# Gathering an expert's rows by a scaled f32 selection and turning them on TensorE, with a freed 4 KB of each partition for a quarter of a down chunk, and the last scatter signalled by quarter

## The chip, the cores and the metric

The kernel runs on one core of a Trainium2 chip. The metric is the device time of one execution in microseconds (us). Engines are named as in the profile: PE is TensorE's matmul stream (PEld its weight loads), DVE is VectorE, ACT is ScalarE, POOL is GpSimd, and SP (SyncE) only issues DMAs here. On PE a matmul has a stationary operand, loaded as weights, and a moving one that streams past it; a tile of 128 x 512 f32 that streams past 128 x 64 weights shows as `128*64 128x512 f32` in the trace.

## What is computed

A decoder block on 256 tokens of 1024 features: token mixing by two recurrences, cross-attention into 256 memory tokens, and a mixture of 32 experts of which each token takes its best four. Everything is f32. The change lies in the mixture and in the final norm.

```python
def moe(h, w_router, b_router, w_gate_up, b_gate_up, w_down, b_down):
    logits = (h2 @ w_router + b_router).astype(jnp.float32)
    top_v, top_i = lax.top_k(logits, TOP_K)
    gates = jax.nn.softmax(top_v, axis=-1).astype(h.dtype)
...
    def expert_block(args):
        xb, e = args
        gu = xb @ w_gate_up[e] + b_gate_up[e]
        gate, up = gu[:, :D_EXPERT], gu[:, D_EXPERT:]
        gate = jnp.minimum(gate, SWIGLU_LIMIT)
        up = jnp.clip(up, -SWIGLU_LIMIT, SWIGLU_LIMIT)
        act = (up + 1.0) * gate * jax.nn.sigmoid(SWIGLU_ALPHA * gate)
        return act @ w_down[e] + b_down[e]
...
    x = x + moe(rmsnorm(x, norm_moe_w[l]), w_router[l], ...)
    return rmsnorm(x, norm_final_w)
```

## The kernel before

**Stages.** Up to about 279 us the kernel does the mixing, the cross-attention and the routing; then come the 32 experts, one after the other, up to about 1173 us; then the final norm and the stores. An expert's block is 64 rows of tokens (`ROWS`); where more than 64 tokens chose an expert, it takes a second block.

**Weights.** An expert has 12.58 MB of weights in six chunks of 2 MB: k 0 to 3 are gate and up, k 4 and 5 are down. They are streamed through a ring of 11 slots of 128 partitions x 4096 f32 columns. A load is written (e, k). SP issues all of them in one fixed order (`L490`; in the loop two chunks at once, a couple, `L474`). Before the loop SP brings the first 11 chunks in pieces, each behind a wait for whatever held the slot's memory in the earlier stages (the activations of the attention, the router's panels). From then on each load waits until PE has used the chunk that its slot held (`chunk_used`). The first loads go in halves: for (1,5), (2,3), (2,4) and (3,4) the first half waits for half of the chunk before to be used (`half_used`); the chunk before (2,3) is (0,4). PE waits for a load's arrival on the semaphore `chunk_in` of its slot. Five experts are written out ahead (`HEAD`), 24 run in a loop of three experts by eight turns, and three are written out behind it.

**One expert on PE.** Gate-up: eight tiles of 128 input features, each as two matmuls of gate and two of up (`pair_of_inner`, `L1180`), on top of a bias that was put into the PSUM banks with the matmuls of `bias_of`. Then the scatter of the expert before (`L1210`) adds its weighted rows onto the tokens' sums in the four banks `bank_y`, the combination matrix of this expert is turned (`L1287`), the activation is turned (`flip_act`, `L1296`), and the down matmuls follow (`pair`, `L1171`). Between these stands the gather of the rows of the next expert.

**The gather.** The normed tokens h2 (without their root mean square, `weigh_rows`) stand in `r_t` as three bf16 parts, `h2_parts`. In the lead, the part of the program ahead of the first expert, ScalarE cuts them (`cut`) and VectorE subtracts (`rest`), in five pieces of three parts; `left_over` in `region10` holds what is still to be cut. `gather` multiplies, for each of eight feature tiles, three parts and two token halves, 128 tokens x 128 features as weights with a bf16 selection `sel` of 128 tokens x 64 rows: 48 small matmuls (`L1225`; in the lead `L1194`), which leave the rows already turned, features on the partitions. The root mean square of the rows comes by another selection, `scaled_sel` in f32 that holds it in place of the ones, times a matrix of ones (`scales`, `L1201`). VectorE copies the result to `row_scales` and multiplies (`scale_xb`, `L2308`) into `xbT`, the stationary operand of gate-up. VectorE makes both selections for each expert (`select`, `select_scaled`; `L2271`, `L2274`).

**The lead.** Per token half the router's result gives the ranking (`rank`), from it the two selections; PE gathers the first half's rows while it waits for the second half's router, then tiles 0 to 3 of the second half, behind a filler (`keep_warm`) and the scales. After VectorE's multiplication the first gate-up starts; tiles 4 to 7 of the second half come between the first and the second gate-up chunk.

**The end.** The final expert's gather and scales are issued too (they fill a fixed place of the program). Then the last scatter adds the last rows, and signals `scattered` after each token half. ScalarE squares the four quarters (token half, feature half) from `bank_y` and adds up; VectorE multiplies by the norm's weights (`weigh_out`); ScalarE takes a first root of each half, VectorE refines it (`final_rms`), and the four quarters are scaled and stored.

## Time and profile before

| | |
|---|---|
| median of 3 runs | 1183.34 us (1183.27 to 1184.69) |
| the profiled execution | 1185.5 us, its span 1183.7 us |
| PE busy | 1133.4 us, 96% of the span |
| DVE / ACT / POOL busy | 381.9 / 181.8 / 21.6 us |
| DMA | 444.24 MB, mean 375 GB/s over the span |
| chain that ended last | PE 65%, DMA 31%, SP's queue 2%, DVE 1% |
| costliest group on PE | gate-up, `L1180` x2048, 464.2 us |
| its idle time before | 36.3 us, 36.2 of it for loads of gate and up |

The span is what the profiler records between the first and the last instruction; the execution's own time is 1.8 us longer. A 96% busy PE does not yet mean that PE sets the time: its share is a mean over stages, and the chain that ended last has 31% of DMA in it. In the timeline a row is a run of instructions of one line: start, time from its first start to its last end, engine, line, operation, output and input, their number, and in brackets how long the engine was idle before and what ended that.

### The profile page before, as it was taken

How to read it: one execution, taken by the hardware profiler on the slowest of the kernel's cores; microseconds unless marked ns; L12 is line 12 of the kernel's file. 1: busy time of each engine (PE TensorE's matmuls, PEld its weight loads, DVE VectorE, ACT ScalarE, POOL GpSimd, SP SyncE). 2: the span in 40 equal slices, each digit the busy share in tenths (PEclk: the TensorE clock that was granted, in tenths of full speed). 3: DMA queues.
4: the chain of work that ended last, by engine and by line, in shares of the span. 5: the costliest groups of instructions: out<-in, count | busy, mean ns of one | idle time of the engine just before them, and what ended most of it. 6: DMA issues, size and time to landing. Idle time of an engine off the chain costs nothing.

```text
span 1183.7 us, 18704 instructions
## 1 busy us (share of the span) xinstructions
PE 1133.4 (96%) x7502; PEld 573.7 (48%) x7503; DVE 381.9 (32%) x891; ACT 181.8 (15%) x395; POOL 21.6 (2%) x65
## 2 busy tenths in 40 slices
PE   8999999999999999999999999999999999999996
PEld 7989889855443433344333333333333333333342
DVE  5888878455221111222211111111111111111112
ACT  4611521343100000000000000000000000000002
POOL 3000010000000000000000000000000000000000
PEclk9999999999999999999999999999999999999999
DMA  9954204989999999999999999999999999999995
GB/s 314 373 176 144 73 10 153 345 330 393 420 427 429 435 430 428 434 431 430 437 427 433 434 427 435 432 429 436 429 433 435 426 435 431 430 435 424 424 425 221
DMA packets 41353, 444.24 MB, mean 375 GB/s; under 512 B 4270, under 2 KB 5656, under 8 KB 24540
## 3 DMA queue, kind: packets, MB, share of 16 engines
q1 hardware_dynamic: 39868, 440.45, 88.8%
q0 software_dynamic: 480, 1.85, 0.6%
q10 hardware_dynamic: 960, 1.31, 0.4%
q8 instruction: 32, 0.52, 0.2%
q14 instruction: 13, 0.11, 0.0%
HBM read 442.55 MB, written 1.05 MB: 375 GB/s over the span
## 4 chain that ended last, share of the span: by engine, by line
PE 65%; DMA 31%; SPq 2%; DVE 1%; ACT 0%; issue 0%; DVEq 0%; ACTq 0%
DMA ring<-in_w_gate_up 30%; PE bank L1180 22%; PE bank L1171 13%; PE bank L736 7%; PE bank L732 4%; PE bank L1210 4%; PE bank L1225 3%; DMA ring<-in_w_in 1%; PE bank L715 1%; PE bank L1107 1%; PE bank L1296 1%; PE bank L1201 1%; SPq L490 1%; PE bank L1287 1%; PE bank L913 1%; PE bank L1019 1%
## 5 line engine op out<-in xcount | busy, mean ns | idle before, releaser
L1180 PE MATMUL bank<-ring,region 128*64 128x512 f32 x2048 | 464.2, 608 | 36.3 <-DMA ring<-in_w_gate_up 36.2
L1180 PEld LDWEIGHTS bank<-ring,region 128*64 128x64 f32 x2048 | 147.0, 140 | 333.9 <-issue 268.4
L1171 PE MATMUL bank<-ring,region 128*64 128x512 f32 x1024 | 226.8, 595 | 0.3 <-ACT region L1419 0.3
L2328 DVE TENSOR_SCALAR region<-bank 128x512 f32<-128x512 f32 x32 | 22.1, 692 | 574.2 <-PE bank L1180 574.2
L1171 PEld LDWEIGHTS bank<-ring,region 128*64 128x64 f32 x1024 | 71.1, 137 | 130.1 <-issue 127.2
L1419 ACT ACTIVATE region<-bank 128x256 f32<-128x256 f32 (+1 forms) x130 | 53.3, 437 | 366.9 <-PE bank L1171 251.1
L1419 ACT ACTIVATE bank<-region 128x512 f32<-128x512 f32 x32 | 19.2, 601 | 452.9 <-DVE region L2328 452.9
L736 PE MATMUL bank<-ring 128*128 128x256 f32 x392 | 86.6, 380 | 0.0
L736 PEld LDWEIGHTS bank<-ring 128*128 128x128 f32 x392 | 73.8, 190 | 10.9 <-issue 0.7
L1210 PE MATMUL bank<-region 64*128 64x512 f32 x264 | 65.6, 615 | 0.1
L1225 PEld LDWEIGHTS bank<-region,r_levels 128*128 128x128 bf16 x1536 | 61.2, 117 | 1.6 <-issue 1.6
L1225 PE MATMUL bank<-region,r_levels 128*128 128x64 bf16 x1536 | 61.4, 197 | 0.0
L732 PE MATMUL bank<-ring 128*128 128x128 f32 x448 | 50.9, 276 | 0.0
L732 PEld LDWEIGHTS bank<-ring 128*128 128x128 f32 x448 | 50.5, 192 | 0.4 <-issue 0.2
L1210 PEld LDWEIGHTS bank<-region 64*128 64x128 f32 x264 | 22.7, 186 | 41.7 <-issue 41.5
L1419 ACT ACTIVATE ring<-bank 128x256 f32<-128x256 f32 (+4 forms) x68 | 27.0, 420 | 96.0 <-PE bank L732 30.7
L2331 DVE TENSOR_SCALAR region<-bank 128x512 f32<-128x512 f32 x32 | 22.1, 692 | 31.9 <-PE bank L1180 31.9
L2471 DVE COPY stat<-bank 128x64 f32<-128x64 f32 x31 | 7.0, 225 | 58.4 <-PE bank L1201 58.4
L2271 DVE TENSOR_SCALAR region<-region 128x64 bf16 (+1 forms) x64 | 13.5, 252 | 37.3 <-issue 37.2
L1419 ACT ACTIVATE r_levels<-ring 128x512 bf16<-128x512 f32 (+4 forms) x30 | 17.5, 584 | 40.8 <-DVE ring L2168 17.5
L1296 PE MATMUL bank<-ident,region 128*128 128x128 f32 x128 | 23.2, 303 | 0.0
L2308 DVE TENSOR_TENSOR region<-bank,stat 128x512 f32<-128x512 f32 (+1 forms) x33 | 22.3, 675 | 2.3 <-PE bank L1194 1.2
(318 smaller groups left out, 772.3 us busy)
## 6 DMA issues: line engine op xcount, KB each, us to landing
ring<-in_w_gate_up SPq DMA_DIRECT2D x48, 4096.0 KB, 30.2
ring<-in_w_down SPq DMA_DIRECT2D x24, 4096.0 KB, 36.9
ring<-in_w_gate_up SPq DMA_DIRECT2D x26, 2048.0 KB, 14.8
ring<-in_w_down SPq DMA_DIRECT2D x10, 2048.0 KB, 13.5
ring<-in_w_in SPq DMA_DIRECT2D x6, 2048.0 KB, 19.2
ring<-in_w_gate_up SPq DMA_DIRECT2D x11, 1024.0 KB, 35.2
ring<-in_w_xkv SPq DMA_DIRECT2D x4, 2048.0 KB, 11.2
ring<-in_w_down SPq DMA_DIRECT2D x7, 1024.0 KB, 8.7
```

The source lines that it names most:

```text
L732: last = pe.matmul(bk[:, i * P:(i + 1) * P], right[:, k, i * P:(i + 1) * P], left[:, k, :], start=(first and i == 0 and k == 0), stop=(k = ...
L736: last = pe.matmul(bk[:, 0:T], left[:, k, :], right[:, k, :], start=(first and k == 0), stop=(k == 3), skip_group_check=True)
L1171: last = pe.matmul(bk[half * ROWS:(half + 1) * ROWS, :], lhs, w[:, half * 512:(half + 1) * 512], start=start, stop=stop, skip_group_check= ...
L1180: last = pe.matmul(rows, lhs, columns[:, half], start=start, stop=stop, skip_group_check=True)
L1210: last = pe.matmul(bank_y[t][half][:, :], combT[rows, t * P:(t + 1) * P], yb[rows, :], start=False, stop=False, skip_group_check=True)
L1225: last = pe.matmul(bank_a[:, k * ROWS:(k + 1) * ROWS], h2_parts[:, i, t, rows_of(k)], sel[:, t, :], start=(i == 0 and t == 0), stop=(i == ...
L1296: last = pe.matmul(bk[:, i * P:(i + 1) * P], src, ident[:, :], start=True, stop=True, is_transpose=True, skip_group_check=True)
L1419: return nc.scalar.activation(out_, in_, func, **kw)
L2271: return v.tensor_scalar(sel[:, t, :], rows, rank_m[:, t, e], None, ALU.is_equal)
L2308: v.tensor_tensor(xbT[:, lo:hi, :], src, row_scales.unsqueeze(1).broadcast_to([P, hi - lo, ROWS]), ALU.mult).then_inc(signal, 1)
L2328: v.tensor_scalar(g_t, bank_g[:, :], LIMIT, None, ALU.min).then_inc(sem["g_clamped"], 1)
L2331: v.tensor_scalar(u_t, bank_u[:, :], LIMIT, -LIMIT, ALU.min, ALU.max).then_inc(sem["u_clamped"], 1)
```

## The change

The three bf16 parts go. h2 stays in f32 in the first 2048 columns of `r_t`, and the third 1024 columns are free: `spare`. `gather(t)` now has the scaled selection (128 tokens x 64 rows) as weights and streams 512 features at a time past it, so two matmuls for a token half and four in all give 64 rows by 1024 features, the feature halves on the two partition halves of `bank_a`. Since the root mean square is in the selection, `sel`, `scales`, `row_scales`, the multiplication and the filler `keep_warm` go. The rows now have tokens on the partitions, so ScalarE copies them out of `bank_a`, reading every fourth column (`take_rows`), PE turns them by four transposes (`turn_rows`, `L1198` of the new file), and VectorE copies them into `xbT` (`take_turned`).

On the loads: the first 1024 columns of chunk (1,5), 512 KB, go to `spare`, behind the third square of the attention's norm (`x1_squared`) and ahead of chunk (1,1); the first half of (1,5) in the ring shrinks accordingly. Columns 3072 to 3583 of (1,4) are loaded behind `x2_squared` 3, its last 512 after the lead's transposes.

```diff
-IN_PARTS = {(E - 1, CHUNKS - 2): 4, (E - 1, CHUNKS - 1): 2, (1, 2): 2, (1, 3): 3, (1, 4): 3}
+IN_PARTS = {(E - 1, CHUNKS - 2): 4, (E - 1, CHUNKS - 1): 2, (1, 2): 2, (1, 3): 3, (1, 4): 4}
-CUTS = 3
+SPARE = (1, CHUNKS - 1)
...
-        act_t = u_t
+        act_t, rows_t = u_t, g_t
...
-        h2_parts = r_t[:, :].bitcast(BF16).rearrange("p (i t n) -> p i t n", i=3, t=NT)
+        h2 = tm(r_t)
+        spare = r_t[:, 2 * D:3 * D]
```

SP's loads:

```diff
+            sp.wait_ge(sem["x1_squared"], NT)
+            sp.dma_start(spare, source(*SPARE)[:, 0:D]).then_inc(sem["spare_in"], 16)
             wait_full(sp, "xo01")
             load_chunk(1, 1)
+            sp.wait_ge(sem["x2_squared"], 3)
+            load_cols(1, 4, 3 * D, SLOT - HALF)
...
-            sp.wait_ge(sem["cut_ready"], CUTS * len(PIECES))
-            load_cols(1, 4, 3 * D, SLOT)
+            sp.wait_ge(sem["lead_turned"], 2)
+            load_cols(1, 4, SLOT - HALF, SLOT)
...
-                    load_cols(e, k, 0, SLOT // 2)
+                    load_cols(e, k, D if (e, k) == SPARE else 0, SLOT // 2)
```

PE's helpers, and the lead:

```diff
+            def gather(t):
+                for half in range(2):
+                    last = pe.matmul(bank_a[half * ROWS:(half + 1) * ROWS, :], scaled_sel[:, t, :], h2[:, t, half * HALF:(half + 1) * HALF],
+                                     start=(t == 0), stop=(t == NT - 1), skip_group_check=True)
                 return last
+            def turn_rows(src, bk, tiles):
+                for a in tiles:
+                    last = pe.matmul(bk[:, a * P:(a + 1) * P], src[:, a * P:(a + 1) * P], ident[:, :], start=True, stop=True,
+                                     is_transpose=True, skip_group_check=True)
                 return last
...
-                    if signal is not None:
-                        last.then_inc(signal, 1)
+                        if signal is not None:
+                            last.then_inc(signal, 1)
...
-            pe.wait_ge(sem["cut_ready"], 2 * CUTS)
-            gather_half(range(KT), 0)
+            pe.wait_ge(sem["xw_ready"], 2)
+            gather(0)
...
-            bias_of(bank_u, D)
+            bias_of(bank_g, 0)
...
-            keep_warm()
-            scales([0])
-            pe.wait_ge(sem["sel_ready"], 1)
-            pe.wait_ge(sem["cut_ready"], 3 * CUTS)
-            gather_half(range(KT // 2), 1)
             pe.wait_ge(sem["scaled_ready"], 1)
-            scales([1]).then_inc(sem["rs_psum"], 1)
+            pe.wait_ge(sem["xw_ready"], len(PIECES))
+            gather(1).then_inc(sem["lead_rows"], 1)
...
-            pe.wait_ge(sem["rs_ready"], 1)
-            bias_of(bank_g, 0)
+            pe.wait_ge(sem["lead_taken"], 1)
+            turn_rows(lead_rows_t, bank_u, range(0, 2)).then_inc(sem["lead_turned"], 1)
+            pe.wait_ge(sem["lead_taken"], 2)
+            turn_rows(lead_rows_t, bank_a, range(2, 4)).then_inc(sem["lead_turned"], 1)
```

One expert on PE (`final` is the last one, `lead` the first):

```diff
+                def next_rows():
+                    pe.wait_ge(sem["scaled_ready"], pe.snap(w1 + 1))
+                    for t in range(NT):
+                        last = gather(t)
+                    last.then_inc(sem["rows_psum"], 1)
+                def turn_next_rows():
+                    pe.wait_ge(sem["rows_taken"], w1)
+                    turn_rows(rows_t, bank_a, range(4)).then_inc(sem["xb_psum"], 1)
...
-                        if final and k < 2:
-                            next_rows(k)
-                        if lead and k == 0:
-                            pe.wait_ge(sem["cut_ready"], len(PIECES) * CUTS)
-                            gather_half(range(KT // 2, KT), 1).then_inc(sem["xb_psum"], 1)
+                        if final and k == 0:
+                            next_rows()
                         if lead and k == 1:
+                            bias_of(bank_u, D, False)
...
+                    if not final:
+                        next_rows()
                     scatter_and_combine()
                     if not final:
-                        next_rows(0)
+                        turn_next_rows()
...
-                    if not final:
-                        next_rows(1)
-                        pe.wait_ge(sem["actT_rest"], w1)
-                        pe.wait_ge(sem["scaled_ready"], pe.snap(w1 + 1))
-                        scales().then_inc(sem["xb_psum"], 1)
...
+                            if in_spare and (j, a) == (DOWN_CHUNKS - 1, 0):
+                                pe.wait_ge(sem["spare_in"], 16)
+                                w = spare
...
                     if final:
-                        pe.wait_ge(sem["scaled_ready"], pe.snap(w1 + 1))
-                        scales().then_inc(sem["xb_psum"], 1)
+                        turn_next_rows()
```

ScalarE, in the lead and in one expert:

```diff
-            def cut(piece, i):
...
-                fn(h2_parts[:, i, t, first:last], left_over[:, first:last], ACT.Copy).then_inc(sem["cut_ready"], 1)
...
+            def take_rows(dst, tiles):
+                c = slice(tiles.start * P, tiles.stop * P)
+                return fn(dst[:, c].rearrange("p (a i) -> p a i", i=P),
+                          bank_a[:, :].rearrange("p (i a) -> p a i", a=ROWS_PER)[:, tiles], ACT.Copy)
+            act.wait_ge(sem["lead_rows"], 1)
+            for a in (0, 2):
+                take_rows(lead_rows_t, slice(a, a + 2)).then_inc(sem["lead_taken"], 1)
...
+                act.wait_ge(sem["rows_psum"], w1)
+                act.wait_ge(sem["sig_ready"], w1)
+                act.wait_ge(sem["u_clamped"], act.snap(2 * w1))
+                take_rows(rows_t, slice(0, ROWS_PER)).then_inc(sem["rows_taken"], 1)
                 act.wait_ge(sem["comb_psum"], w1)
```

ScalarE behind the last expert:

```diff
+            squared_quarters = [(0, 0), (0, 1), (1, 1), (1, 0)]
+            def half_root(t, squares_of):
+                act.wait_ge(sem["parts_ready"], t + 1)
+                fn(roots[:, t:t + 1], squares_of, ACT.Sqrt, bias=parts_of_mean[:, t:t + 1]).then_inc(sem["roots_ready"], 1)
             act.wait_ge(sem["scattered"], 1)
-            out_squares(0, 0)
-            act.wait_ge(sem["weighed"], 1)
-            out_squares(0, 1)
+            out_squares(0)
             act.wait_ge(sem["scattered"], 2)
-            out_squares(1, 0)
-            out_squares(1, 1)
+            out_squares(1)
+            act.wait_ge(sem["scattered"], 4)
+            out_squares(2)
+            act.wait_ge(sem["out_squared"], 2)
+            half_root(0, ssq[:, 5:6])
+            act.wait_ge(sem["weighed"], 2)
+            out_squares(3)
             act.wait_ge(sem["out_squared"], 2 * NT)
+            half_root(1, ssq[:, 6:7])
             act.wait_ge(sem["weighed"], 3)
```

VectorE, in the lead and behind the last expert (in one expert `take_turned` takes the place of the multiplication):

```diff
-            def select_half(t, e, rows):
-                return v.tensor_scalar(sel[:, t, :], rows, rank_m[:, t, e], None, ALU.is_equal)
...
-            def scale_xb(lo, hi, signal):
...
+            def take_turned(bk, first, last, signal):
+                src = bk[:, first * P:last * P].rearrange("p (a h r) -> p h a r", h=2, r=ROWS)
+                v.tensor_copy(xbT.rearrange("p (h a) r -> p h a r", h=2)[:, :, first:last, :], src).then_inc(signal, 1)
...
-            def rest(piece, i):
...
-            dve.wait_ge(sem["rs_psum"], 1)
-            v.tensor_copy(row_scales, bank_g[:, 0:ROWS]).then_inc(sem["rs_ready"], 1)
-            dve.wait_ge(sem["rs_ready"], 1)
-            scale_xb(0, KT // 2, sem["xb_ready"])
-            rest(4, 1)
+            dve.wait_ge(sem["lead_turned"], 1)
+            take_turned(bank_u, 0, 2, sem["xb_ready"])
...
-            dve.wait_ge(sem["xb_psum"], 1)
-            scale_xb(KT // 2, KT, sem["xb_rest"])
+            dve.wait_ge(sem["lead_turned"], 2)
+            take_turned(bank_a, 2, 4, sem["xb_rest"])
...
+            dve.wait_ge(sem["out_squared"], 1)
+            v.tensor_scalar(parts_of_mean[:, 0:1], ssq[:, 4:5], EPS, None, ALU.add).then_inc(sem["parts_ready"], 1)
+            weigh_out(0, 0)
+            dve.wait_ge(sem["scattered"], 3)
+            weigh_out(1, 0)
+            dve.wait_ge(sem["out_squared"], 3)
+            v.tensor_scalar(parts_of_mean[:, 1:2], ssq[:, 7:8], EPS, None, ALU.add).then_inc(sem["parts_ready"], 1)
             weigh_out(0, 1)
```

**What stands in a row on PE in the lead,** from the second half's ranking to the first gate-up. `region` and `r_levels` as inputs of `L1194` are `h2_parts` and `sel`. Before:

```order
L1188 MATMUL bank<-region,ident 128x256 [waits iota_ready]
L1201 MATMUL bank<-scaled_sel,region 128x64
L1194 MATMUL bank<-region,r_levels 128x64 [waits cut_ready,sel_ready]
L1194 MATMUL bank<-region,r_levels 128x64 x11
L1201 MATMUL bank<-scaled_sel,region 128x64 [waits scaled_ready]
L1255 MATMUL bank<-ident,region 1x32 [waits nb_ready]
L1256 MATMUL bank<-region 1x32
L1257 MATMUL bank<-region 32x1
L1180 MATMUL bank<-region 64x512 [waits rs_ready]
L1180 MATMUL bank<-region 64x512
...
L1180 MATMUL bank<-ring,region 64x512 [waits chunk_in0,xb_ready]
```

After (`r_levels` in `L1191` is h2 in f32, `ring` in `L1198` the copied rows):

```order
L1191 MATMUL bank<-r_levels,scaled_sel 64x512 [waits xw_ready,scaled_ready,iota_ready]
L1191 MATMUL bank<-r_levels,scaled_sel 64x512
L1235 MATMUL bank<-ident,region 1x32 [waits nb_ready]
L1236 MATMUL bank<-region 1x32
L1237 MATMUL bank<-region 32x1
L1198 MATMUL bank<-ident,ring 128x128 [waits lead_taken]
L1198 MATMUL bank<-ident,ring 128x128
L1198 MATMUL bank<-ident,ring 128x128 [waits lead_taken]
L1198 MATMUL bank<-ident,ring 128x128
...
L1182 MATMUL bank<-ring,region 64x512 [waits chunk_in0,xb_ready]
```

Two gather matmuls stand for the filler, twelve bf16 matmuls and the two scales; the gate's bias has gone ahead, the up's behind the second chunk; and the first gate-up is now preceded by two pairs of transposes that wait for ScalarE.

**One expert on PE,** from the scatter of the expert before to the first down matmul. Before:

```order
L1210 MATMUL bank<-region 128x512 [waits yb_ready]
...
L1287 MATMUL bank<-ident,region 128x128 [waits selg_ready]
...
L1225 MATMUL bank<-region,r_levels 128x64 [waits sel_ready]
L1225 MATMUL bank<-region,r_levels 128x64 x23
L1296 MATMUL bank<-ident,region 128x128 [waits act_rest,act_ready]
L1296 MATMUL bank<-ident,region 128x128 x3
L1225 MATMUL bank<-region,r_levels 128x64 [waits sel_ready]
L1225 MATMUL bank<-region,r_levels 128x64 x23
L1201 MATMUL bank<-scaled_sel,region 128x64 [waits scaled_ready,actT_rest]
...
L1171 MATMUL bank<-ring,region 64x512 [waits chunk_in10,actT_ready,comb_ready]
```

After, in expert 1, whose last rows show the quarter in `spare`:

```order
L1191 MATMUL bank<-r_levels,scaled_sel 64x512 [waits scaled_ready]
L1191 MATMUL bank<-r_levels,scaled_sel 64x512 x3
L1208 MATMUL bank<-region 128x512 [waits yb_ready]
L1208 MATMUL bank<-region 128x512 x3
...
L1277 MATMUL bank<-ident,region 128x128
L1198 MATMUL bank<-ident,region 128x128 [waits rows_taken]
L1198 MATMUL bank<-ident,region 128x128 x3
L1286 MATMUL bank<-ident,region 128x128 [waits act_rest,act_ready]
...
L1173 MATMUL bank<-ring,region 64x512 [waits chunk_in10,actT_ready,comb_ready]
...
L1173 MATMUL bank<-r_levels,region 64x512 [waits spare_in,chunk_in0]
```

The gather stands ahead of the scatter, its transposes behind the combination matrix, and between the activation's transposes (`L1296`, now `L1286`) and the down matmuls (`L1171`, now `L1173`) nothing is left.

**SP's loads around the lead.** Before:

```order
L490 DMA ring<-in_w_gate_up 128x1024 [waits bank_full0]
L490 DMA ring<-in_w_gate_up 128x4096 [waits bank_full2]
L490 DMA ring<-in_w_down 128x1024 [waits seeded]
L490 DMA ring<-in_w_gate_up 128x2048 [waits panel_half]
L490 DMA ring<-in_w_gate_up 128x2048 [waits bank_full7]
L490 DMA ring<-in_w_gate_up 128x2048 [waits xw_ready]
L490 DMA ring<-in_w_down 128x2048 [waits seeded,bank_full1]
L490 DMA ring<-in_w_down 128x1024 [waits cut_ready]
L544 TENSOR_LOAD region [waits table_ready]
...
L490 DMA ring<-in_w_down 128x2048 [waits half_used]
```

After:

```order
L488 DMA ring<-in_w_gate_up 128x1024 [waits bank_full0]
L521 DMA r_levels<-in_w_down 128x1024 [waits x1_squared]
L488 DMA ring<-in_w_gate_up 128x4096 [waits bank_full2]
L488 DMA ring<-in_w_down 128x512 [waits x2_squared]
L488 DMA ring<-in_w_down 128x1024 [waits seeded]
L488 DMA ring<-in_w_gate_up 128x2048 [waits panel_half]
L488 DMA ring<-in_w_gate_up 128x2048 [waits bank_full7]
L488 DMA ring<-in_w_gate_up 128x2048 [waits xw_ready]
L488 DMA ring<-in_w_down 128x2048 [waits seeded,bank_full1]
L488 DMA ring<-in_w_down 128x512 [waits lead_turned]
...
L488 DMA ring<-in_w_down 128x1024 [waits half_used]
```

A load into `spare` and 512 columns of (1,4) stand ahead of pieces that they did not precede, and the last 512 columns of (1,4) wait for the transposes instead of the last cut.

## Rows read from the trace of the kernel before

**Rows 1.** Chain of waits, two experts: start us, us, what ran.

```profile
332.48 14.19 PE bank L1180 x68
...
358.59 14.19 PE bank L1180 x68
```

**Rows 2.** Timeline of PE: gate-up after waits for loads, loop and end.

```profile
576.08 7.09 PE L1180 MATMUL bank<-ring,region 128*64 128x512 f32 x32 [1.21 <-DMA ring<-in_w_gate_up]
...
605.22 8.78 PE L1180 MATMUL bank<-ring,region 128*64 128x512 f32 x32 [2.62 <-DMA ring<-in_w_gate_up]
...
1130.17 2.80 PE L1180 MATMUL bank<-ring,region 128*64 128x512 f32 x12 [0.44 <-DMA ring<-in_w_gate_up]
...
1160.38 1.08 PE L1180 MATMUL bank<-ring,region 128*64 128x512 f32 x4 [0.42 <-DMA ring<-in_w_gate_up]
```

**Rows 3.** Stretches: us, busy us (x) PE PEld DVE ACT POOL, PEclk, DMA share, GB/s.

```profile
258.00:264.00 6.00, 6.00 (x27) 3.54 (x26) 3.58 (x9) 1.59 (x3) 0.00 (x0) 1.00 0.23 85
268.00:272.00 4.00, 4.00 (x22) 3.50 (x21) 3.06 (x13) 3.21 (x9) 0.00 (x0) 1.00 0.68 238
302.00:306.00 4.00, 4.00 (x22) 1.32 (x20) 0.39 (x2) 0.00 (x0) 0.00 (x0) 1.00 0.95 367
600.00:1090.00 490.00, 457.10 (x2800) 180.03 (x2797) 90.38 (x238) 37.61 (x84) 0.00 (x0) 0.97 1.00 432
606.00:608.00 2.00, 2.00 (x8) 0.61 (x6) 0.00 (x0) 0.00 (x0) 0.00 (x0) 0.50 1.10 475
```

**Rows 4.** Loads issued at 262.94, 269.51, 294.49, 301.26, 313.74 us; last column: us to landing.

```profile
ring<-in_w_gate_up SPq DMA_DIRECT2D x1, 2048.0 KB, 8.5
...
ring<-in_w_down SPq DMA_DIRECT2D x1, 512.0 KB, 3.5
...
ring<-in_w_gate_up SPq DMA_DIRECT2D x1, 2048.0 KB, 11.4
...
ring<-in_w_gate_up SPq DMA_DIRECT2D x1, 1024.0 KB, 7.1
...
ring<-in_w_gate_up SPq DMA_DIRECT2D x1, 2048.0 KB, 11.9
```

**Rows 5.** Timeline of DVE and PE in the lead, up to the first gate-up.

```profile
276.88 0.25 DVE L2271 TENSOR_SCALAR region<-region 128x64 bf16<-128x64 f32 x1
277.05 0.31 DVE L2274 TENSOR_SCALAR scaled_sel<-region,rstd 128x64 f32<-128x64 f32 x1
...
278.31 0.42 DVE L2308 TENSOR_TENSOR region<-bank,stat 128x256 f32<-128x256 f32 x1
...
278.79 1.08 PE L1180 MATMUL bank<-ring,region 128*64 128x512 f32 x4
```

**Rows 6.** Timeline of ACT and PE at the end.

```profile
1164.64 0.94 ACT L1419 ACTIVATE region<-bank 128x256 f32<-128x256 f32 x3 [0.51 <-PE bank L1287]
...
1173.22 1.13 PE L1210 MATMUL bank<-region 64*128 64x512 f32 x4
...
1174.39 0.60 ACT L1419 ACTIVATE r_levels<-bank 128x512 f32<-128x512 f32 x1 [1.23 <-PE bank L1210]
...
1177.34 0.48 ACT L1419 ACTIVATE stat<-stat 128x1 f32<-128x1 f32 x2 [0.31 <-DVE ring L2486]
```

**Rows 7.** Timeline of PE, one expert of the loop behind its gate-up.

```profile
585.02 0.44 PE L1287 MATMUL bank<-ident,region 128*128 128x128 f32 x2
585.29 0.96 PE L1225 MATMUL bank<-region,r_levels 128*128 128x64 bf16 x24
586.09 0.72 PE L1296 MATMUL bank<-ident,region 128*128 128x128 f32 x4
586.65 0.95 PE L1225 MATMUL bank<-region,r_levels 128*128 128x64 bf16 x24
...
588.00 7.09 PE L1171 MATMUL bank<-ring,region 128*64 128x512 f32 x32
```

**Rows 8.** DMA queues from 300 to 480 us: packets, MB, share of 16 engines.

```profile
q8 instruction: 10, 0.16, 0.4%
```

117 lines of the change are left out of this document (20 added, 97 removed).

## The prediction

> **What bounds the kernel now.** I read the chain of waits first. In the expert loop it is a chain of matmuls only: the same 68 gate-up matmuls start at 332.48 and at 358.59 us, so one expert costs TensorE 26.11 us [rows 1]. From 565 us on the chain runs through the ring's loads instead, so I went to TensorE's timeline: the second half of the gate-up work starts at 576.08 and 605.22, 29.14 us apart, each time after a wait for a load [rows 2]. The stretches give the same from the other side: 432 GB/s and a DMA share of 1.00 from 600 to 1090 us [rows 3]. An expert's 12.58 MB at 432 GB/s are 29.1 us. So the loop is bound by DMA, TensorE has 3 us to spare in each expert, and TensorE's head start of 26.11 against 29.14 is only the ring (11 chunks, filled ahead) running empty. What counts is therefore when the stream of loads becomes gapless, how much it still has to bring, and what follows the last load.
>
> The last two experts are the exception. TensorE waits 0.44 us at 1130.17, works 30 us without a gap and waits 0.42 us at 1160.38 for the last gate-up tile [rows 2]: there TensorE and DMA are within 0.4 us of each other, and a longer expert is hidden no further.
>
> The stream's start needs a closer look. DMA does 85 GB/s from 258 to 264 us, 238 from 268 to 272 and 367 from 302 to 306 [rows 3]. The last dip lies where the reload of chunk (2,3) waits for TensorE to use half of chunk (0,4). The load ahead of it lands at 294.49 + 11.4 = 305.9, this half at 301.26 + 7.1 = 308.4 [rows 4]: 2.5 us apart, and its 1.05 MB take 2.43 at 432 GB/s. A load counts as landed when the last of its 16 engines is done. So the other engines ran dry for a moment, the slowest one did not: before, this release is just early enough.
>
> **The lead, until the first gate-up.** Removed on VectorE and ScalarE are fifteen cuts to bf16 and ten subtractions. They ran beside TensorE, which has no idle time until 272 us (the stretch 268 to 272 is 4.00 of 4.00 us busy, [rows 3]), so taking them away moves the router's result by nothing. After the second half's ranking the chain is new. Of the two selections the scaled one alone is left and starts where the first stood, at 276.88; it takes 0.31 [rows 5], to 277.19. The f32 gather of the second token half is four matmul records on an idle array, 1.08 us for the first gate-up's four [rows 5]: 278.3 with its hand-over of 0.06. ScalarE copies 256 columns, 0.38 (the three copies of 0.94 us in [rows 6] are 0.31 apart); two transposes take 0.44 [rows 7]; VectorE takes 256 columns in 0.42 [rows 5]. With a hand-over of 0.05 each the first gate-up starts at 279.8 instead of 278.79: **+1.0 us** (+0.7 if each copy costs only its spacing, +1.4 if ScalarE's read across every fourth column costs double; no row shows that read). The gather of the first token half stands where 24 bf16 matmuls stood, in a wait for the router, and costs nothing there; if the router came sooner it would cost up to 1.08.
>
> **One expert on TensorE.** Removed: 24 gather matmuls, 585.29 to 586.09, 0.80; again 24 and the four records of the scales, 586.65 to 588.00, 1.35 [rows 7]; together 2.15. Added: eight f32 records at the gate-up's 7.09 / 32 = 0.22 each [rows 2], 1.77, and four transposes like the activation's four, 586.09 to 586.65, 0.56 [rows 7]; together 2.33. The copy of the gathered rows by ScalarE runs behind scatter and combine and is done before its transposes. What goes is the cover: the second gather stood between turning the activation and the down matmuls. Now these wait for ScalarE's copy of 0.38, of which the other two transposes hide 0.28, and for two hand-overs: about +0.3 (0 to +0.5). Sum **+0.5 us** an expert, 26.6 against 29.14: hidden in the loop. In the last two experts it eats the 0.42 us of [rows 2], at no cost if it stays at 0.48; the final expert's two gathers become one of equal length. Bounds there 0 to +0.2.
>
> **The loads.** Moved early: 512 KB of a down chunk into the freed columns, issued in the idle stretch 258 to 264; 256 KB of (1,4), and 512 KB of it sooner, in the stretch 268 to 272. Their waits (third square, first two seeds) are in SP's queue ahead of the loads of (1,2) to (1,5), but ScalarE has less ahead of them, so nothing is held. The first two, 0.79 MB, are 1.82 us less for the stream afterwards: the load at 305.9 could land at 304.1 and the half of (2,3) at 306.5. It cannot, because its release is later: lead +1.0, expert 0 +0.4 (its 0.5 less rounding; the 12 late gather matmuls go, the up bias comes in) make the issue 301.26 + 1.4 = 302.7. An empty queue lands 2048 KB in 8.5 us and 512 KB in 3.5 [rows 4]; less 4.86 and 1.21 of transfer that is 3.6 and 2.3 before the bytes count. So the half lands at 302.7 + (2.3 to 3.6) + 2.43 = 307.4 to 308.7, against 308.4. I take the middle for a size between the two rows: **-0.35 us** (-1.0 to +0.3). The prefetch is mostly spent on the longer lead.
>
> **Shorter code.** From 300 to 480 us ten packets of 16 KB of instructions go over the same engines [rows 8]; the stretch from 480 to 1090 us lists no such queue. One packet takes one engine 16 KB at 27 GB/s (a sixteenth of 432), 0.6 us. What the slowest engine lost follows from two landings: chunk (3,0) at 313.74 + 11.9 = 325.6 [rows 4], and the couple whose landing ends the wait at 576.08 [rows 2]. Between them lie 11 chunks and 20 couples, 107.0 MB, 247.6 us at 432 GB/s; it took 250.4, so 2.8 lost. An expert's matmul records fall from 166 to 126 (48 of the gather and 4 of the scales become 8 and 4), so a quarter of the packets goes: **-0.65 us** (0 if the slowest engine is hit as often, -1.4 if half as often).
> The Trainium skill's "Runtime: NRT & Kernel Launch", Terms, says that an engine's instruction memory is refilled in 16 KiB blocks; the packets here agree (ten, 0.16 MB). By itself it gives no price.
>
> **The end.** In the final expert ScalarE gets the 0.6 us copy of the next rows behind its table load, ahead of the copies at 1164.64 [rows 6]: **+0.1** (0 to +0.3). The quarter signals bring little: the first scatter's four records end 1.13 us after 1173.22, at 1174.35, and ScalarE starts its square at 1174.39 [rows 6]; the two quarters of a token half run side by side on two row halves of the array, and the first ends no sooner alone. The roots wait 0.31 us for the third weighing [rows 6], which is now done before; the squares no longer wait for the first weighing either, but the last square now waits for the second. I take **-0.25** (-0.5 to 0).
>
> **Sum.** -0.35 - 0.65 + 0 + 0.1 - 0.25 = -1.15 us. The profiled execution took 1185.5 us (span 1183.7), 2.2 above the median of the runs, so it would become 1184.35; off the median of 1183.34 that is **1182.2 us**, 0.1% less. This kernel's measurement can tell about 0.2%, 2.4 us.
>
> **Rival 1: the prefetch comes through.** If an issued load's first bytes arrive sooner than 2.3 us, or the lead is not longer, the 1.82 us stay: with 0.65 and 0.5 of the tail -3.0, 1180.4. For it: the dips of [rows 3] are real idle time. Against: the release at 301.26 has under a microsecond of slack [rows 4].
>
> **Rival 2: the lead at half clock, slower.** TensorE loses the matmul that kept it busy in the lead and now waits there for ScalarE and VectorE in turn. After 2.62 us of waiting at 605.22 the same 32 records took 8.78 us instead of 7.09 [rows 2], and from 606 to 608 the granted clock was 0.50, 1.2 GHz [rows 3]. That at the first gate-up delays every release by 1.7: 308.4 becomes 309.1 to 310.4, +1.35 instead of -0.35, in all +0.55, or +1.2 if the code saves nothing: 1183.9 to 1184.5; if the clock stays low over a second chunk, another 1.7, up to 1186.2. It decides from a wait like the one of 2.62 us; one of 1.21 left the clock at full [rows 2], and the lead's single waits are 0.4 to 0.7, so I hold it unlikely.
> The Trainium skill's "TensorE: Matmul & The Clock Gate", Part 1, says that the half clock is the default and only activity lifts it, which speaks against this lead; the row at 605.22 agrees that idling costs it.
>
> **Rival 3: a wait that no row shows** (the turned second half taken late behind VectorE's table arithmetic, or the down matmuls waiting over a microsecond in the last two experts): +1 to +3, 1184.5 to 1186.
>
> **Chances.** Forecast 0.58 (0.50 within 0.2%, 0.08 faster by the ends of its terms); rival 1 0.20 (0.16 faster, 0.04 within); rival 2 0.14 (0.09 within, 0.05 slower); rival 3 0.08 (0.03 within, 0.05 slower). So faster 0.24, same 0.66, slower 0.10. The forecast's own terms run from about -2.8 to +0.7. The range takes in rival 1 with half of what the code could still add to it (1180.0) and rival 3 to its middle (1185.3), and leaves out the rest of both and the end of rival 2, 2 in 10 with what is unforeseen.
>
> **What would show it.** In the changed profile: first gate-up at 279.8; chunk (0,4)'s half used near 302.7; experts 26.6 us apart at first; seven or eight 16 KB packets instead of ten; a DMA dip before 305 us deeper than 367 GB/s; no change in when ScalarE's first square follows the last scatter; roots 0.3 sooner. I am wrong if the first gate-up is not later, if the loop stops being 29.14 us an expert, or if TensorE waits over 0.5 us before the down matmuls.

## The result and the profile after

The changed kernel takes 1186.84 us (median of 22 runs, 1185.39 to 1189.79), the kernel before 1184.65 us in the same comparison (22 runs, 1183.21 to 1188.39): a ratio of 1.0019 with a 95% interval of 1.0012 to 1.0026, **2.2 us slower**. A second measurement beside other kernels gave 1.0015 (1.0006 to 1.0024). 1182.2 us was forecast, and the range ended at 1185.3. The forecast was taken off 1183.34 us, the median of the kernel before over three runs; over 22 it is 1184.65. So of the 4.6 us between forecast and result 3.3 are the change's: -1.15 was said and +2.2 came.

The two profiled executions hide this: both spans are 1183.7 us. SP's requests show why. The third load of the ring, (0,2), went out at 219.03 us before and at 217.67 after, and the 1.36 us between them are already there at the start, ahead of everything that the change touches. So times of the two executions are compared here as counted from that load: to the end of the span it is 964.7 us before and 966.0 after, +1.3. What is left to +2.2 this pair does not show: executions of the changed kernel differ by up to 4.4 us, and the profiled one was the fastest of them.

The page of the changed kernel, its engines, its chain and the down matmuls (busy, mean ns | idle before, what ended it):

```profile
PE 1129.7 (95%) x6180; PEld 556.6 (47%) x6181; DVE 355.5 (30%) x784; ACT 193.7 (16%) x414; POOL 22.1 (2%) x65
...
PE 68%; DMA 28%; issue 1%; SPq 1%; ACT 1%; DVE 1%; ACTq 0%; DVEq 0%
...
L1173 PE MATMUL bank<-ring,region 128*64 128x512 f32 x1020 | 226.1, 595 | 11.2 <-ACT region L1407 7.0
```

TensorE has less work than before (1129.7 against 1133.4 us), and yet the down matmuls, which waited 0.3 us in the whole kernel before, now wait 11.2. The chain of waits shows one such wait, in the seventh expert (start us, us, what):

```profile
456.62 0.44 PE bank L1198 x4
457.05 0.25 PE bank L1286 x2
457.31 0.02 issue
457.33 0.39 ACT region L1407
457.72 0.23 issue
457.95 7.09 PE bank L1173 x32
```

Before, a gather and the scales stood between the activation's transposes and the down matmuls [rows 7]. Now nothing does, and ScalarE's copy of 0.39 us lies bare on TensorE's chain. From the first down matmul of expert 0 to that of expert 6 it was 455.98 - 299.29 = 156.69 us before, 26.1 an expert, and is 457.95 - 298.85 = 159.10, **26.5 an expert**. That is still far below the 29.14 us of an expert's loads. What it does to the loads stands in SP's timeline, at the request for the couple (8,0) and (8,1), which waits until expert 6 has used its down chunks (first before, then after), and in what became of this request (last column: us from issue to landing, same order):

```profile
463.11 0.33 SPq L474 DMA_DIRECT2D ring<-in_w_gate_up  x1
...
465.07 0.33 SPq L472 DMA_DIRECT2D ring<-in_w_gate_up  x1
```

```profile
ring<-in_w_gate_up SPq DMA_DIRECT2D x1, 4096.0 KB, 15.7
...
ring<-in_w_gate_up SPq DMA_DIRECT2D x1, 4096.0 KB, 12.5
```

Counted from load (0,2) the request came 244.08 us later before and 247.40 after, +3.32: 0.9 from the lead and the first expert, up to the release of half of (0,4), and six experts of 0.4. Before, its last byte landed 15.7 us after the request; after, 12.5. I read the difference as some 3 us of earlier loads that were still queued on the slowest DMA engine before, and nothing of the kind after. The stretches around it, before and then after (columns as in [rows 3]):

```profile
464.00:468.00 4.00, 4.00 (x20) 1.30 (x18) 0.00 (x0) 0.00 (x0) 0.00 (x0) 1.00 1.06 451
...
464.00:468.00 4.00, 4.00 (x24) 1.52 (x22) 0.00 (x0) 0.60 (x1) 0.00 (x0) 1.00 0.77 258
```

451 GB/s became 258: the stream of loads ran dry. The same happened earlier, behind the longer lead (before, then after):

```profile
282.00:290.00 8.00, 8.00 (x52) 2.90 (x49) 1.63 (x6) 1.31 (x2) 0.00 (x0) 1.00 1.02 396
...
282.00:290.00 8.00, 8.00 (x42) 2.68 (x40) 1.20 (x5) 1.67 (x2) 0.00 (x0) 1.00 0.94 324
```

### The profile page after: what moved, and what is told of

It reads as the page before. It is cut to its first block, busy times and chain, and to the rows that moved or that the text cites. A ratio compares the mean times of both kernels' runs of the same rounds, so it can differ in the third digit from the quotient of the medians.

```text
span 1183.7 us, 15977 instructions
## 1 busy us (share of the span) xinstructions
PE 1129.7 (95%) x6180; PEld 556.6 (47%) x6181; DVE 355.5 (30%) x784; ACT 193.7 (16%) x414; POOL 22.1 (2%) x65
## 4 chain that ended last, share of the span: by engine, by line
PE 68%; DMA 28%; issue 1%; SPq 1%; ACT 1%; DVE 1%; ACTq 0%; DVEq 0%
DMA ring<-in_w_gate_up 27%; PE bank L1182 24%; PE bank L1173 14%; PE bank L738 7%; PE bank L734 4%; PE bank L1208 4%; PE bank L1191 3%; PE bank L717 1%; DMA ring<-in_w_in 1%; PE bank L1109 1%; PE bank L1198 1%; PE bank L1277 1%; PE bank L1286 1%; PE bank L915 1%; PE bank L1021 1%
## 5 line engine op out<-in xcount | busy, mean ns | idle before, releaser
L1182 PEld LDWEIGHTS bank<-ring,region 128*64 128x64 f32 x2048 | 159.6, 139 | 311.4 <-issue 258.3
L1173 PE MATMUL bank<-ring,region 128*64 128x512 f32 x1020 | 226.1, 595 | 11.2 <-ACT region L1407 7.0
L1173 PEld LDWEIGHTS bank<-ring,region 128*64 128x64 f32 x1020 | 78.5, 137 | 136.5 <-issue 135.7
L1407 ACT ACTIVATE region<-bank 128x256 f32<-128x256 f32 (+1 forms) x162 | 72.2, 467 | 362.4 <-PE bank L1173 224.7
L1191 PE MATMUL bank<-r_levels,scaled_sel 128*64 128x512 f32 x264 | 62.8, 593 | 0.8 <-issue 0.8
L1191 PEld LDWEIGHTS bank<-r_levels,scaled_sel 128*64 128x64 f32 x264 | 20.0, 137 | 36.3 <-issue 36.2
L2282 DVE TENSOR_SCALAR region<-region 128x128 f32 (+1 forms) x64 | 19.3, 343 | 56.5 <-PE bank L1277 56.5
L2261 DVE TENSOR_SCALAR scaled_sel<-region,rstd 128x64 f32 (+1 forms) x64 | 17.3, 312 | 31.7 <-issue 31.6
L2289 DVE COPY region<-bank 128x512 f32<-128x512 f32 (+1 forms) x33 | 22.0, 667 | 1.7 <-PE bank L1198 1.7
L2308 DVE SCALAR_TENSOR_TENSOR region<-region 128x512 f32<-128x512 f32 x32 | 22.1, 692 | 1.1
L1182 PE MATMUL bank<-region 128*64 128x512 bf16 x132 | 21.0, 388 | 0.0
```

The lines of the kernel that those rows point to most:

```text
L1173: last = pe.matmul(bk[half * ROWS:(half + 1) * ROWS, :], lhs, w[:, half * 512:(half + 1) * 512], start=start, stop=stop, skip_group_check= ...
L1182: last = pe.matmul(rows, lhs, columns[:, half], start=start, stop=stop, skip_group_check=True)
L1191: last = pe.matmul(bank_a[half * ROWS:(half + 1) * ROWS, :], scaled_sel[:, t, :], h2[:, t, half * HALF:(half + 1) * HALF], start=(t == 0), ...
L1407: return nc.scalar.activation(out_, in_, func, **kw)
L2282: ins = v.tensor_scalar(both, rows.unsqueeze(1).broadcast_to([P, 2, ROWS]), rank_m[:, t, e], gate_tok[:, t, e], ALU.is_equal, ALU.mult)
L2289: v.tensor_copy(xbT.rearrange("p (h a) r -> p h a r", h=2)[:, :, first:last, :], src).then_inc(signal, 1)
```

## The experiments

Theory A: the time is lost where the stream has no request, at (8,0) above all. Theory B, the prediction's: an expert's length is hidden, and the loss lies in which DMA engine happens to be held up. Theory C came up with the first runs: the clock falls in the lead. All runs in one table. The second column is the request of (8,0) and the third the end of the span, both counted from load (0,2) in the one profiled execution; the ratio is that of the timed runs with its interval.

| kernel | request | end | ratio to before |
|---|---|---|---|
| before | 244.08 | 964.7 | 1 |
| changed | 247.40 | 966.0 | 1.0019 (1.0012 to 1.0026) |
| e8_changed_again | 247.46 | 966.3 | 1.0015 (1.0006 to 1.0024) |
| e3_no_prefetch | 247.41 | 965.9 | 1.0010 (1.0001 to 1.0020) |
| e5_filled_lead | 247.39 | 966.2 | 1.0013 (1.0005 to 1.0022) |
| e1_flip_first | 246.04 | 965.7 | 1.0012 (1.0001 to 1.0024) |
| e9_flip_again | 247.44 | 966.8 | 1.0010 (0.9998 to 1.0023) |
| e6_flip_and_fill | 244.87 | 964.3 | 0.9997 (0.9988 to 1.0007) |
| e10_fixed_no_prefetch | 244.85 | 964.8 | 1.0001 (0.9991 to 1.0010) |
| e4_late_lead | 244.89 | 964.9 | 0.9999 (0.9988 to 1.0010) |
| e2_slow_expert | 247.17 | 966.3 | 1.0006 (0.9993 to 1.0018) |
| e11_slow_head | 248.47 | 967.4 | 1.0027 (1.0017 to 1.0037) |
| e7_slower_expert | 250.21 | 969.1 | 1.0042 (1.0027 to 1.0057) |

**The kernel before, with longer experts.** e2, e7 and e11 add nothing but transposes whose result is there already.

```diff
-                    for t in range(NT):
+                    for t in list(range(NT)) * times:
                         last = pe.matmul(bank_d[:, t * P:(t + 1) * P], selg[:, t, :], ident[:, :], start=True, stop=True,
```

> The kernel before with nothing changed but that each expert except the last three turns its combination matrix three times (the same values): four more transposes, 4 x 0.135 = +0.54 us of TensorE an expert, 26.65 instead of 26.11; lead, loads and tail as before. Theory A: the couple requested at 463.11 us before is requested 3.5 to 3.8 us later, which leaves the stream without a request for about 3 us; the fastest engine lands 13 us behind the couple before instead of 9.8, and the time grows, by 0.5 us if only the engine that was slowest anyway counts (its landing at 478.9 against 466.9 + 12.5 = 479.4) to 3 us if all count: I say 1.0013. Theory B, as my prediction had it (26.65 against 29.14, hidden): 1.0000.

> The kernel before, with each expert except the last three turning its combination matrix five times: 8 x 0.135 = +1.08 us of TensorE an expert, 27.2 us, still 1.9 us under the 29.14 us that the loads of an expert take. Theory A: the request of the couple at 463.1 us comes 7 x 1.08 = 7.5 us later, 0.35 of it was slack, so every DMA engine stands still for about 7 us once, of which a part comes back because the engine that was behind catches up: +4 to +6.5 us, 1.0034 to 1.0055. Theory B, as my prediction had it (hidden in the loop): 1.0000.

> The kernel before, with the combination matrix turned five times in the first five experts alone (e7_slower_expert did so in 29 of 32). The request at 463.1 us came 6.1 us later there for seven slower experts. Theory A (only what comes ahead of that one request counts): five of seven, 4.4 us later, engines' landing 4.0 us later, and of that, as in e7_slower_expert, some 1.3 us come back: +2.7 us, 1.0017 to 1.0028. If an expert's length counts everywhere alike: 5 of 29 parts of the 4.4 us there, +0.8 us, 1.0006.

An added transpose took 0.11 us, not the 0.135 that I put in, so e2's expert is 26.5 and e7's 27.0 us. TensorE's timeline of e7 has the ten transposes and no wait, and its stretch over the loop shows 432 GB/s, bound by DMA as before:

```profile
456.46 1.31 PE L1287 MATMUL bank<-ident,region 128*128 128x128 f32 x10
...
600.00:1090.00 490.00, 468.94 (x2946) 195.93 (x2944) 89.50 (x234) 38.16 (x85) 0.00 (x0) 0.98 1.00 432
```

And yet it takes 0.42% or some 5 us more, as theory A had it, and not nothing. Its request for (8,0), and the stretch at it:

```profile
467.46 0.33 SPq L474 DMA_DIRECT2D ring<-in_w_gate_up  x1
...
466.00:470.00 4.00, 4.00 (x24) 1.49 (x22) 0.00 (x0) 0.60 (x1) 0.00 (x0) 1.00 0.58 176
```

e11 slows five experts in 32 and loses 0.27%, two thirds of what e7 loses with 29. So an expert's length does not count everywhere alike. e7's request comes 1.74 us later than e11's (250.21 against 248.47) and its end 1.7 us later (969.1 against 967.4): the 22 experts that e7 lengthens behind the request add nothing that shows. The length counts up to this request, and is hidden behind it. Not all of it is lost at (8,0): by the trace's landing records, in the mean of the 16 DMA engines, the couple (5,2) and (5,3), requested at 384.75 us before, already lands 1.0 us later in the changed kernel and 2.0 in e11; (8,0) lands 1.8 and 3.3 us later. e2 alone (1.0006) does not tell A from B by its time; its end (+1.6 us) agrees with A.

**The changed kernel with the wait covered.** e1 and e9 turn the activation ahead of the next rows, so that ScalarE's copy lies beside the rows' transposes.

```diff
-                    if not final:
-                        turn_next_rows()
                     pe.wait_ge(sem["act_ready"], w1)
...
                     flip_act(bank_g, 1, final).then_inc(sem["actT_rest_psum"], 1)
+                    if not final:
+                        turn_next_rows()
                     pe.wait_ge(sem["comb_ready"], w1)
```

> The changed kernel with one order altered on TensorE: in every expert but the last, the activation is turned ahead of the next rows, so that ScalarE's copies of the activation lie beside the rows' four transposes and the down matmuls (L1173) no longer wait 0.28 to 0.42 us for them. Theory A (the stream of loads waits for releases): with seven experts 0.3 to 0.4 shorter the couple of chunks that the changed kernel requests at 465.08 us is requested about 2 us sooner, its fastest engine lands 9.7 to 10.0 us behind the couple before (11.6 in the changed kernel, 9.8 before), and the time falls by 0.7 to 1.8 us against the changed kernel: 1.0003 to 1.0013 of the kernel before. Theory B (an expert's length is hidden in the loop, the loss is in how single DMA engines happen to be held up): experts get shorter, the time stays at 1.0019.

The wait is gone: behind the transposes the down matmuls follow at once (PE in e6, which has the same order):

```profile
455.64 0.64 PE L1287 MATMUL bank<-ident,region 128*128 128x128 f32 x4
456.12 0.60 PE L1198 MATMUL bank<-ident,region 128*128 128x128 f32 x4
456.74 7.09 PE L1173 MATMUL bank<-ring,region 128*64 128x512 f32 x32
```

But e1's request came only 1.4 us sooner, since its lead was longer. TensorE's timeline of e1 and two stretches (PEclk is the seventh figure, behind the five engines):

```profile
276.50 1.98 PE L1191 MATMUL bank<-r_levels,scaled_sel 128*64 128x512 f32 x4 [0.75 <-issue]
...
276.00:278.00 2.00, 1.50 (x4) 0.33 (x4) 0.71 (x5) 0.00 (x0) 0.00 (x0) 0.62 0.98 389
278.00:280.00 2.00, 1.88 (x12) 1.05 (x10) 0.32 (x1) 0.66 (x2) 0.00 (x0) 0.52 1.04 434
```

The gather that took 1.08 us in the changed kernel's profile took 1.98 here, behind the same 0.75 us of waiting: the granted clock was at 0.5, 1.2 GHz, in the lead. This is the rival of the prediction that I held unlikely. e5 and e6 put a filler into that wait, in the changed kernel and in e1's.

```diff
             pe.wait_ge(sem["iota_ready"], 1)
+            pe.matmul(bank_u[:, 0:T], ident[:, :], iota, start=True, stop=True)
             pe.wait_ge(sem["scaled_ready"], 1)
```

> The changed kernel with one f32 filler (128x256, about 0.54 us) on TensorE in the lead, where it otherwise waits 0.75 us for the scaled selection; nothing else. Theory C (the lead falls to half clock in part of the executions, as the run e1_flip_first showed it with a granted clock of 0.62 and 0.52 from 276 to 280 us and 1.98 us for the second gather instead of 1.08): the filler keeps the clock, the first gate-up comes about 3.5 us behind the ranking's first matmul in every execution, and the time falls by up to 1.1 us at the median: 1.0008 to 1.0017 of the kernel before. If the clock plays no part in the median: 1.0019 as the changed kernel.

> The changed kernel with both: the activation turned ahead of the next rows, and the filler in the lead's wait. Theory A and C together: an expert of 26.1 us, a lead of 3.5 us behind the ranking at full clock, the couple that the changed kernel requests at 465.08 us requested about 2.5 us sooner in its own execution, counted from the first loads; what is left against the kernel before is a lead 1.0 us longer, less 0.25 us at the end: 1.0000 to 1.0006. Theory B (neither plays a part): 1.0019.

> The changed kernel unchanged, beside the three others on one chip, so that they stand against it directly and its lead is seen once more. 1.0019; theory A: its couple is requested 267.2 us behind the second load of the ring (263.9 before). Theory C: a lead either as in the first profile (second gather 1.08 us) or at half clock (near 2 us), and in the second case everything behind it about 1.1 us later.

> The changed kernel with the activation turned ahead of the next rows and no filler in the lead, as e1_flip_first, once more: its profile had the lead at half clock, so what the order alone brings is open. Theory A (the order is the cause): with a lead at full clock the couple is requested 264.7 us behind the second load, as in e6_flip_and_fill, and the time is 0.9997 to 1.0006. Theory C (the clock in the lead has a large part): 1.0010 or more, and again a lead at half clock.

The filler alone (1.0013 against 1.0015 beside it) brings nothing that can be told. The order with the filler takes the **whole loss back**: 0.9997. The order alone lies between, 1.0012 and 1.0010, and its two profiles are the two with the lead at half clock; e9's lasted longer, from 276 past 282 us:

```profile
280.00:282.00 2.00, 2.00 (x6) 0.52 (x6) 1.79 (x13) 0.00 (x0) 0.00 (x0) 0.50 0.99 415
282.00:284.00 2.00, 2.00 (x10) 0.66 (x8) 0.74 (x3) 0.00 (x0) 0.00 (x0) 0.84 0.30 118
```

That cost e9 2.6 us at the request (247.44 against e6's 244.87). Of five profiles with the new lead and no filler two show it, of three with the filler none, of five with the old lead none. The Trainium skill's "TensorE: Matmul & The Clock Gate", Part 1, says that the same kernel can meet the gate differently from run to run; these profiles agree. The wait alone does not decide it: in the loop of before, too, one wait of 2.61 us left the clock at full where the next one like it did not:

```profile
838.33 7.09 PE L1180 MATMUL bank<-ring,region 128*64 128x512 f32 x32 [2.61 <-DMA ring<-in_w_gate_up]
867.47 8.78 PE L1180 MATMUL bank<-ring,region 128*64 128x512 f32 x32 [2.62 <-DMA ring<-in_w_gate_up]
```

The granted clock of most executions is on record and says how much of the 2.2 us this makes. A mean of 0.984 or less came in 7 of 24 executions of e1 and e9, in 4 of 33 of the changed kernel, in none of 35 with the filler (e5, e6, e10), but also in 17 of 93 of the kernel before; only profiles show where in an execution the clock fell. Without these executions the medians are 1184.0 us before, 1186.8 and 1186.5 for the changed kernel (its two measurements) and 1185.3 and 1185.0 for the order alone. So the half clock is not what makes the changed kernel slower, and the order alone gives back more than half of the loss; what lies between that and e6's 1184.3 stays open.

**The lead and the prefetch.** e4 makes the lead of the kernel before longer:

```diff
             pe.wait_ge(sem["rs_ready"], 1)
+            keep_warm()
+            keep_warm()
             bias_of(bank_g, 0)
```

e3 and e10 take the early loads out of the changed kernel and of e6:

```diff
-            sp.wait_ge(sem["x1_squared"], NT)
-            sp.dma_start(spare, source(*SPARE)[:, 0:D]).then_inc(sem["spare_in"], 16)
...
-            sp.wait_ge(sem["x2_squared"], 3)
-            load_cols(1, 4, 3 * D, SLOT - HALF)
...
-            load_cols(1, 4, SLOT - HALF, SLOT)
+            load_cols(1, 4, 3 * D, SLOT)
...
-                    load_cols(e, k, D if (e, k) == SPARE else 0, SLOT // 2)
+                    load_cols(e, k, 0, SLOT // 2)
```

> The kernel before with its first gate-up about 1.0 us later (two more fillers of 0.54 us on TensorE, right ahead of the gate's bias in the lead); nothing else. Theory A: every release is 1.0 us later, the stream is dry for longer at 282 to 306 us and once more ahead of the couple requested at 463.1 us; fastest engine +1.0 us from there on, time +0.4 to +1.2: 1.0003 to 1.0010. Theory B (a lead of +1 us is taken up by the ring): 1.0000.

> The changed kernel without its early loads: nothing goes to the spare columns, chunk (1,5) is loaded whole into the ring, and columns 3072 to 4095 of (1,4) follow the lead's transposes in one piece. Theory A: from 282 to 290 us the changed kernel's DMA moves some 0.9 MB less than it could because no load is released, so the 0.79 MB that are now loaded there fill that hole: the same time as the changed kernel, 1.0019 (to 1.0024), and 400 GB/s or more from 282 to 290 us. If the prefetch carries its 1.82 us, the time rises to 1.0034.

> e6_flip_and_fill without the early loads (nothing in the spare columns, chunk (1,5) whole in the ring, the last quarter of (1,4) in one piece). Here the later tight request no longer hides what the prefetch does. Theory A (the stream is dry from 282 to 290 us because of releases, so bytes loaded ahead only widen that hole): +0.1 to +0.5 us, 0.9998 to 1.0002, engines' mean landing near 306 us at most 0.5 us later. If the prefetch carries its 1.82 us: 1.0012 or more.

e4 requests (8,0) 0.8 us later and ends 0.2 us later, 0.9999: one microsecond in the lead alone costs less than can be told. e3 is no slower than the changed kernel (1.0010 against 1.0015 to 1.0019): there the prefetch brings nothing that can be told. Its 400 GB/s from 282 to 290 us were a miss, 339 came. From 39 to 89 us behind load (0,2), 258 to 308 us before, the packets in the trace sum to 17.46 MB in the changed kernel, 17.48 in e3, 17.51 in e6, 17.56 in e10 and 17.79 in the kernel before: what is loaded ahead is missing in the stream afterwards. e10 ends 0.5 us later than e6, but the engines' mean landing at (8,0) is as late in both, 0.42 and 0.45 us behind that of before, and the times (1.0001 against 0.9997) show no difference; so the 0.5 is not shown to be the prefetch's. The 1.82 us of my first rival are in neither.

## Why the prediction was wrong, step by step

**The lead: right.** From the ranking's first matmul to the first gate-up it was 278.79 - 276.22 = 2.57 us; after, in TensorE's timeline:

```profile
274.84 0.18 PE L1224 MATMUL bank<-region 128*128 128x32 bf16 x1 [0.42 <-DVE region L2246]
...
275.93 1.08 PE L1191 MATMUL bank<-r_levels,scaled_sel 128*64 128x512 f32 x4 [0.75 <-issue]
...
277.48 0.71 PE L1198 MATMUL bank<-ident,ring 128*128 128x128 f32 x4 [0.23 <-ACT ring L1407]
278.43 7.09 PE L1182 MATMUL bank<-ring,region 128*64 128x512 f32 x32 [0.24 <-DVE region L2289]
```

3.59, so +1.02 against +1.0, at full clock. The chance of a half clock there (0.14 for that rival) was too low: I had taken single waits of 0.4 to 0.7 us as harmless, and in e1 and e9 the clock was down at the second gather, behind waits of 0.17, 0.43 and 0.75 us.

**One expert: right in size.** +0.5 was said and +0.40 came, the wait for ScalarE among it as worked out.

**"Hidden in the loop": the step that failed.** I set 26.6 us against 29.14 and called the difference a reserve. It becomes one only as the experts go by. The ring is a chain of requests, each with a slack of its own against the stream, and I had worked out one, at (0,4) [rows 4]. The request of (8,0) in the kernel before leaves it 463.11 + 15.7 = 478.8 us for the last landing, and with an empty queue, by the 12.5 us of the changed kernel, 475.6: 3.2 us of slack on the slowest engine. On the fastest engine, by the trace's landing records, the couple before it landed at 465.43 and this one at 475.19, 9.76 apart, the length of a couple. Behind the dry stretch of the changed kernel that engine landed 11.7 us after the request (465.07 to 476.76); 463.11 + 11.7 = 474.8, so there the slack was some 0.4. The request came 3.3 us later. In the mean of its 16 engines the stream was 0.8 us late at the couple before and 1.8 us at (8,0). The request and its landings stood in the trace of before; for an empty queue it has only the 8.5 us of 2048 KB [rows 4], with 4.86 for as much again 13.4 us, which would have told of a slack of some 2.3 us on the slowest engine. None of the three signs that were to show me wrong came: the first gate-up was later as said, the stretch from 600 to 1090 us still shows 432 GB/s, and the wait before the down matmuls is 0.28 to 0.42 us.

**The loads: mis-sized, with the wrong sign.** -0.35 us was said for the landing of the half of (2,3), between -1.0 and +0.3. Its request came near where I had it, at 300.82 + 1.36 = 302.2 us against 302.7, but it took 6.8 us to land, not the 4.7 to 6.0 that an empty queue was to give:

```profile
ring<-in_w_gate_up SPq DMA_DIRECT2D x1, 1024.0 KB, 6.8
```

That is 309.0 us against 308.4 before, **+0.6**. The load ahead of it, which the prefetch was to let land 1.8 us sooner, landed 0.4 later, at 293.69 + 11.2 + 1.36 = 306.3 against 305.9. What the prefetch loads early is missing in the stream behind it (17.46 MB in the changed kernel, 17.48 without it in e3); I read it as the longer lead holding the releases back, so that no other bytes could take their place. I had subtracted the prefetch's bytes from a stream that I took to be without gaps up to there.

**Shorter code: the count right, the gain not there.** Seven packets instead of ten go over the engines from 300 to 480 us, as said ([rows 8] before; by the packet records each took its engine 1.0 to 1.1 us, not 0.6):

```profile
q8 instruction: 7, 0.11, 0.3%
```

The -0.65 us rested on the slowest engine keeping what the packets had cost it. By the landing records the 16 engines were 3.7 us apart at (8,0) before and 0.8 after, and at the couple ahead of it 3.0 and 2.3: the dry stretch let those behind catch up. Later packets set them apart again, and before the last loads the difference was 3.8 and 3.0. So I take it that the packets that had been hidden under the old straggler counted now. TensorE's waits for loads agree (before, then after, each at the same expert):

```profile
692.64 7.09 PE L1180 MATMUL bank<-ring,region 128*64 128x512 f32 x32 [1.12 <-DMA ring<-in_w_gate_up]
721.78 8.66 PE L1180 MATMUL bank<-ring,region 128*64 128x512 f32 x32 [2.63 <-DMA ring<-in_w_gate_up]
...
1071.44 7.09 PE L1180 MATMUL bank<-ring,region 128*64 128x512 f32 x32 [1.11 <-DMA ring<-in_w_gate_up]
```

```profile
691.29 8.67 PE L1182 MATMUL bank<-ring,region 128*64 128x512 f32 x32 [2.31 <-DMA ring<-in_w_gate_up]
721.13 7.09 PE L1182 MATMUL bank<-ring,region 128*64 128x512 f32 x32 [1.43 <-DMA ring<-in_w_gate_up]
...
1071.57 7.09 PE L1182 MATMUL bank<-ring,region 128*64 128x512 f32 x32 [0.61 <-DMA ring<-in_w_gate_up]
```

With the 1.36 us between the executions added, the changed kernel is level at 691 (-1.35), 0.7 late at 721 (-0.65) and 1.5 late at 1071 (+0.13). That this is how the loss reaches the end is read from the records of single executions; no run isolated it.

**The end: right.** The last scatter and VectorE's last instruction, of before (the scatter's start is in [rows 6]) and then of after:

```profile
1179.11 0.74 DVE L2509 SCALAR_TENSOR_TENSOR ring<-bank,rstd,ring 128x512 f32<-128x512 f32 x1
```

```profile
1173.40 1.99 PE L1208 MATMUL bank<-region 64*128 64x512 f32 x8
...
1179.03 0.75 DVE L2463 SCALAR_TENSOR_TENSOR ring<-bank,rstd,ring 128x512 f32<-128x512 f32 x1
```

From 1173.22 to 1179.85 it was 6.63 us, from 1173.40 to 1179.78 it is 6.38: the -0.25 that was said. ScalarE's copy of the next rows in the final expert cost nothing (0.32 us of waiting ahead of its down matmuls against 0.31).

So of the sum -1.15, the -1.0 for prefetch and code did not come. Everything ahead of the end, said as -0.9 with ScalarE's +0.1, was +1.5 in the profiled pair: its +1.3, and the 0.25 that the end gave back.

**A version that mends it.** e6 is level with the kernel before and ends 0.4 us sooner in its profile, not a gain that can be told from none.

## What to carry to other kernels

A ring that is bound by DMA can still have requests that TensorE releases just in time: list every request with its issue and its landing against that of an empty queue, and take the smallest slack ahead of the change's effect, not the loop's mean. When an instruction that covered a hand-over is moved, look for another that can stand there; here the order of two groups of transposes, with a filler in the lead, decided 2 us. Behind waits of TensorE that are short and harmless in time the clock can still be lower, in some executions and not in others, so one profile is no proof that it is not.

## What was not expected of the hardware

A stream of loads that ran dry brought its 16 engines level again (2.3 us apart at the couple ahead, 0.8 at the one behind, where the kernel before has 3.0 and 3.7). So the time lost on the fastest engine (2.9 us at (8,0): 476.76 + 1.36 against 475.19) did not come out at the last landing of that couple, which is level with before, but, as far as single executions show it, only as later packets set the engines apart. And the half clock came in the lead for the same instructions and the same 0.75 us of waiting in two profiles (granted clock 0.50 to 0.62 from 276 to 280 us) and not in three others (1.00).
